# RMSNorm as two pipelined passes with Ln and Exp, and work moved to GpSimd, in a conditioned decoder block

**Profile.** One profiled execution on the slowest core, in us unless ns is written; L12 is line 12 of the kernel. 1 busy time (PEld: TensorE's weight loads), 2 busy tenths in 40 slices (PEclk: granted clock), 3 DMA queues, 4 the chain that ended last, 5 costly groups with the idle time before them and its releaser, 6 DMA issues.

```text
span 1219.4 us, 12961 instructions; the slowest of 8 cores (1208.2 to 1219.4 us)
## 1 busy us (share of the span) xinstructions
PE 994.4 (82%) x4312; PEld 435.8 (36%) x4400; DVE 517.4 (42%) x681; ACT 313.9 (26%) x464; POOL 58.4 (5%) x75
## 2 busy tenths in 40 slices
PE   1033799888799999999884899999999999999511
PEld 0010244333344444444331344444444444444100
DVE  2568682333376544444366422213522252256411
ACT  2074421333311222222046411111011101102344
POOL 0000000000000000000000000000000000000444
PEclk9986899998999999999997899999999999999765
DMA  9971392000423010110503011221112211110122
GB/s 264 285 233 38 114 282 50 1 1 1 70 35 70 1 26 10 35 35 13 92 1 70 1 35 35 40 46 37 35 29 41 53 27 27 30 23 1 69 104 103
DMA packets 17328, 74.99 MB, mean 61 GB/s; under 512 B 1520, under 2 KB 1776, under 8 KB 11120
## 3 DMA queue, kind: packets, MB, share of 16 engines
q0 software_dynamic: 4752, 31.56, 14.8%
q1 hardware_dynamic: 11472, 40.51, 10.0%
q10 hardware_dynamic: 1040, 2.10, 0.6%
HBM read 97.32 MB, written 8.39 MB: 87 GB/s over the span
## 4 chain that ended last, share of the span: by engine, by line
PE 71%; DVE 9%; ACT 8%; DMA 7%; issue 4%; POOL 1%; SPq 0%; ACTq 0%; DVEq 0%; POOLq 0%
PE ps L331 68%; ACT arena L310 6%; DMA arena<-wada 4%; DVE arena L394 3%; DVE arena L313 3%; DMA outT<-arena 2%; PE ps L391 2%; ACT L310 1%; DVE arena L423 1%; DVE arena L499 1%; DMA arena<-w 1%; POOL arena L313 1%; DVE arena L320 1%; DVE arena L317 0%; PE ps L472 0%
## 5 line engine op out<-in xcount | busy, mean ns | idle before, releaser
L331 PE MATMUL ps<-arena 128*128 128x512 bf16 x4189 | 944.4, 385 | 28.1 <-ACT arena L310 16.4
L331 PEld LDWEIGHTS ps<-arena 128*128 128x128 bf16 x4272 | 423.0, 99 | 546.5 <-issue 59.2
L313 DVE TENSOR_TENSOR arena<-ps,arena 128x512 bf16<-128x512 f32 (+1 forms) x156 | 107.6, 691 | 316.3 <-PE ps L331 240.3
L317 DVE SCALAR_TENSOR_TENSOR arena<-ps,arena 128x512 f32<-128x512 f32 (+1 forms) x208 | 153.5, 749 | 118.9 <-PE ps L331 75.2
L310 ACT ACTIVATE arena<-arena 128x512 bf16<-128x512 f32 (+2 forms) x213 | 142.8, 709 | 237.0 <-DVE arena L313 78.3
L391 PE MATMUL ps<-arena 128*128 128x512 bf16 x92 | 44.9, 516 | 162.4 <-ACT arena L310 160.8
L310 ACT ACTIVATE arena<-ps 128x512 f32<-128x512 f32 x108 | 64.2, 597 | 391.7 <-PE ps L331 335.9
L310 ACT ACTIVATE arena<-ps,arena 128x512 f32<-128x512 f32 x124 | 83.1, 686 | 227.6 <-PE ps L331 197.3
L313 DVE TENSOR_TENSOR arena<-arena 128x512 f32<-128x512 f32 (+3 forms) x130 | 87.3, 682 | 19.3 <-ACT arena L310 12.1
L394 DVE RECIPROCAL arena<-arena 128x512 f32<-128x512 f32 x12 | 40.2, 3353 | 95.3 <-ACT arena L310 95.3
L391 PEld LDWEIGHTS ps<-arena 128*128 128x128 bf16 x96 | 9.8, 102 | 197.1 <-issue 196.2
(11 more groups left out here) (14 smaller groups left out, 15.8 us busy)
## 6 DMA issues: line engine op xcount, KB each, us to landing
arena<-wada SPq DMA_DIRECT2D x24, 1024.0 KB, 13.7
arena<-w POOLq DMA_DIRECT2D x24, 1024.0 KB, 9.2
outT<-arena SPq DMA_DIRECT2D x32, 256.0 KB, 2.3
arena<-xT SPq DMA_DIRECT2D x3, 2048.0 KB, 25.3
arena<-wd POOLq DMA_DIRECT2D x8, 768.0 KB, 6.8
arena<-xT ACTq DMA_DIRECT2D x1, 2048.0 KB, 23.1
arena<-cb SPq DMA_DIRECT2D x1, 512.0 KB, 10.4
arena<-vecs SPq DMA_DIRECT2D x1, 128.0 KB, 3.0
```

The source lines that it names most:

```text
L313: sch.op(eng, lambda e: e.tensor_tensor(out=out, in0=in0, in1=in1, op=op), reads=reads, writes=writes)
L317: sch.op("dve", lambda e: e.scalar_tensor_tensor(out=out, in0=in0, scalar=scalar, in1=in1, op0=op0, op1=op1), reads=reads, writes=writes)
L331: fns.append(lambda e, lt=lt, rh=rh, i=i: e.matmul(bank[b], lhsT=lt, rhs=rh, start=(i == 0), stop=(i == n - 1)))
```

**Timings so far.**

| | before |
|---|---|
| time, two runs | 1220.31 and 1308.65 us (median 1264.48) |
| profiled execution, its own time | 1220.99 us |
| its span on the slowest core | 1219.4 us (cores 1208.2 to 1219.4) |
| TensorE busy | 994.4 us, 82% |
| VectorE / ScalarE / GpSimd busy | 517.4 / 313.9 / 58.4 us |
| TensorE waiting in L391 for ScalarE | 160.8 us, 44 waits |
| TensorE busy from 1144 to 1219 us | 20.94 of 75 us |

**Computes.**

```python
mod = silu(c) @ w_ada + b_ada
sh1, sc1, gt1, sh2, sc2, gt2 = split(mod, 6)
h = rmsnorm(x, norm1_g) * (1 + sc1) + sh1
conf_in, sc_in, gate_in = split(h @ w_in)
u_a, u_b = split(conf_in + b_glu, 2)
u = causal_dwconv(u_a * sigmoid(u_b), conf_dw_w) + conf_dw_b   # 31 taps
u = silu(layernorm(u, conf_ln_g, conf_ln_b))
y_a = u @ conf_w_out + conf_b_out
g_b, g_c, v = split(sc_in, 3)
y_b = (g_b * causal_dwconv(g_c * v, sc_dw_w)) @ sc_w_out       # 3 taps
ga, gb = split(sigmoid(gate_in + b_gate), 2)
x = x + gt1 * ((ga * y_a + gb * y_b) @ w_o)
h2 = rmsnorm(x, norm2_g) * (1 + sc2) + sh2
f_g, f_u = split(h2 @ w_gu, 2)
x = x + gt2 * ((silu(f_g) * f_u) @ w_down)
return rmsnorm(x, final_g)
# rmsnorm(x, g) = x * rsqrt(mean(x*x) + 1e-6) * g, over the 1024 channels
```

**Modification.**

`rms_norm` is split into `norm_stats` and `norm_apply`. The reciprocal square root is computed by two ScalarE functions (Ln, then Exp with scale -0.5) instead of Sqrt and a VectorE reciprocal, in the convolution's layer norm too; rstd has two buffers. Around w_o and the last down product `norm_pipeline` issues the statistics of range r-1 and then the application of range r-2 after the products of range r. The multiplications by rstd alternate between VectorE and GpSimd; in the final norm the even tiles are done by one VectorE operation, the odd ones by GpSimd and ScalarE. The diagonal matrices are built on GpSimd. Temporaries move by some addresses.

```diff
@@ -254,12 +254,13 @@
             t.sq = [bfap(M + base + i * 1024, TU) for i in range(2)]
             t.B_sq = [mbuf(tag + "sq%d" % i, base + i * 1024, 1024) for i in range(2)]
             t.sqv = f32ap(M + base + 2048, TU); t.B_sqv = mbuf(tag + "sqv", base + 2048, 2048)
-            t.rstd = f32ap(M + base + 4096, TU); t.B_rstd = mbuf(tag + "rstd", base + 4096, 2048)
-            t.tmp = [f32ap(M + base + 6144 + i * 2048, TU) for i in range(2)]
-            t.B_tmp = [mbuf(tag + "tmp%d" % i, base + 6144 + i * 2048, 2048) for i in range(2)]
+            t.rstd = [f32ap(M + base + 4096 + i * 2048, TU) for i in range(2)]
+            t.B_rstd = [mbuf(tag + "rstd%d" % i, base + 4096 + i * 2048, 2048) for i in range(2)]
+            t.tmp = [f32ap(M + base + 8192 + i * 2048, TU) for i in range(2)]
+            t.B_tmp = [mbuf(tag + "tmp%d" % i, base + 8192 + i * 2048, 2048) for i in range(2)]
             return t
 
-        NT_U = norm_temps(54528, "u")
+        NT_U = norm_temps(52480, "u")
         NT_N = norm_temps(93440, "n")
         otile_sem = [dsem("d_ot%d" % i) for i in range(2)]
         O_OT = 86016
@@ -382,29 +383,51 @@
                                                        op0=ALU.add, op1=ALU.mult), reads=[B_mod, B_vec], writes=[B_gm])
 
 
-        def rms_norm(r, mode):
+        def norm_stats(r, mode):
             t = NT_U if mode == 1 else NT_N
-            sq, B_sq, sqv, B_sqv, rstd, B_rstd, tmp, B_tmp = t.sq, t.B_sq, t.sqv, t.B_sqv, t.rstd, t.B_rstd, t.tmp, t.B_tmp
             for k in range(KD):
                 i = k % 2
-                ACT(sq[i], xs[:, k * S + r * TU: k * S + (r + 1) * TU], AF.Square, [B_xs[k][r]], [B_sq[i]])
-                sch.pe_group([lambda e, i=i, k=k: e.matmul(bank[6], lhsT=ones_d, rhs=sq[i], start=(k == 0), stop=(k == KD - 1))],
-                             reads=[B_sq[i], B_cst], writes=[B_bank[6]])
-            ACT(sqv, bank[6], AF.Sqrt, [B_bank[6], B_vec], [B_sqv], bias=vcol(C_EPSR))
-            sch.op("dve", lambda e: e.reciprocal(out=rstd, in_=sqv), reads=[B_sqv], writes=[B_rstd])
+                ACT(t.sq[i], xs[:, k * S + r * TU: k * S + (r + 1) * TU], AF.Square, [B_xs[k][r]], [t.B_sq[i]])
+                sch.pe_group([lambda e, i=i, k=k, t=t: e.matmul(bank[6], lhsT=ones_d, rhs=t.sq[i], start=(k == 0), stop=(k == KD - 1))],
+                             reads=[t.B_sq[i], B_cst], writes=[B_bank[6]])
+            ACT(t.sqv, bank[6], AF.Ln, [B_bank[6], B_vec], [t.B_sqv], bias=vcol(C_EPSR))
+            ACT(t.rstd[r % 2], t.sqv, AF.Exp, [t.B_sqv], [t.B_rstd[r % 2]], scale=-0.5)
+
+        def norm_apply(r, mode):
+            t = NT_U if mode == 1 else NT_N
+            rstd, B_rstd = t.rstd[r % 2], t.B_rstd[r % 2]
             for k in range(KD):
                 i = k % 2
+                eng = "dve" if i == 0 else "pool"
                 xk = xs[:, k * S + r * TU: k * S + (r + 1) * TU]
                 if mode == "final":
-                    TT(tmp[i], xk, rstd, ALU.mult, [B_xs[k][r], B_rstd], [B_tmp[i]], eng="pool")
-                    ACT(otile[i], tmp[i], AF.Identity, [B_tmp[i], B_vec], [B_ot[i]], scale=vcol(C_GF + k))
+                    if i == 0:
+                        STT(otile[i], xk, vcol(C_GF + k), rstd, ALU.mult, ALU.mult, [B_xs[k][r], B_rstd, B_vec], [B_ot[i]])
+                    else:
+                        TT(t.tmp[i], xk, rstd, ALU.mult, [B_xs[k][r], B_rstd], [t.B_tmp[i]], eng="pool")
+                        ACT(otile[i], t.tmp[i], AF.Identity, [t.B_tmp[i], B_vec], [B_ot[i]], scale=vcol(C_GF + k))
                     sch.dma("sp", otile_sem[i], lambda e, i=i, k=k: e.dma_start(out=outT3[:, k, R(r)], in_=otile[i]),
                             reads=[B_ot[i]])
                 else:
                     gcol, shcol = (0, 0) if mode == 1 else (8, 24)
-                    TT(tmp[i], xk, rstd, ALU.mult, [B_xs[k][r], B_rstd], [B_tmp[i]])
-                    ACT(hbuf[:, k * S + r * TU: k * S + (r + 1) * TU], tmp[i], AF.Identity, [B_tmp[i], B_gm, B_mod], [B_h[k][r]],
+                    TT(t.tmp[i], xk, rstd, ALU.mult, [B_xs[k][r], B_rstd], [t.B_tmp[i]], eng=eng)
+                    ACT(hbuf[:, k * S + r * TU: k * S + (r + 1) * TU], t.tmp[i], AF.Identity, [t.B_tmp[i], B_gm, B_mod], [B_h[k][r]],
                         bias=mod[:, shcol + k: shcol + k + 1], scale=gm[:, gcol + k: gcol + k + 1])
+
+        def rms_norm(r, mode):
+            norm_stats(r, mode)
+            norm_apply(r, mode)
+
+        def norm_pipeline(units_fn, mode):
+            units_fn(0)
+            for r in range(1, NR):
+                units_fn(r)
+                norm_stats(r - 1, mode)
+                if r >= 2:
+                    norm_apply(r - 2, mode)
+            norm_stats(NR - 1, mode)
+            norm_apply(NR - 2, mode)
+            norm_apply(NR - 1, mode)
 
         def checkpoint(n):
             if stop is not None and n == stop:
@@ -420,7 +443,7 @@
                 o3 = bass.AP(dj.tensor, dj.offset, [list(dj.ap[0]), [128, 31], [1, 128]])
                 i3 = bass.AP(ident.tensor, ident.offset, [list(ident.ap[0]), [0, 31], [1, 128]])
                 w3 = bass.AP(wj.tensor, wj.offset, [list(wj.ap[0]), [1, 31], [0, 128]])
-                sch.op("dve", lambda e, o3=o3, i3=i3, w3=w3: e.tensor_tensor(out=o3, in0=i3, in1=w3, op=ALU.mult),
+                sch.op("pool", lambda e, o3=o3, i3=i3, w3=w3: e.tensor_tensor(out=o3, in0=i3, in1=w3, op=ALU.mult),
                        reads=[B_cst, B_vec], writes=[B_diag[j]])
             checkpoint(1)
 
@@ -495,8 +518,8 @@
                 ACT(mean_sb, bank[6], AF.Identity, [B_bank[6]], [B_mean])
                 STT(sqv2, mean_sb, -1.0, mean_sb, ALU.mult, ALU.mult, [B_mean], [B_sqv2])
                 TT(sqv2, bank[7], sqv2, ALU.add, [B_bank[7], B_sqv2], [B_sqv2])
-                ACT(sqv2, sqv2, AF.Sqrt, [B_sqv2, B_vec], [B_sqv2], bias=vcol(C_EPSL))
-                sch.op("dve", lambda e: e.reciprocal(out=rstd2, in_=sqv2), reads=[B_sqv2], writes=[B_rstd2])
+                ACT(sqv2, sqv2, AF.Ln, [B_sqv2, B_vec], [B_sqv2], bias=vcol(C_EPSL))
+                ACT(rstd2, sqv2, AF.Exp, [B_sqv2], [B_rstd2], scale=-0.5)
                 for j in range(4):
                     i = j % 2
                     TT(t1[i], c32[:, j * TU:(j + 1) * TU], mean_sb, ALU.subtract, [B_c32[j], B_mean], [B_t1[i]])
@@ -585,11 +608,7 @@
                     xk = xs[:, m * S + r * TU: m * S + (r + 1) * TU]
                     STT(xk, bank[b], mod[:, 16 + m:17 + m], xk, ALU.mult, ALU.add, [B_bank[b], B_mod, B_xs[m][r]], [B_xs[m][r]])
 
-            wo_units(0)
-            for r in range(1, NR):
-                wo_units(r)
-                rms_norm(r - 1, 2)
-            rms_norm(NR - 1, 2)
+            norm_pipeline(wo_units, 2)
 
             checkpoint(6)
             ffn_slots = ["C", "D", "A", "B"]
@@ -648,12 +667,10 @@
                         for r in range(NR):
                             unit(m, r)
                 else:
-                    for r in range(NR):
+                    def last_units(r):
                         for m in range(KD):
                             unit(m, r)
-                        if r > 0:
-                            rms_norm(r - 1, "final")
-                    rms_norm(NR - 1, "final")
+                    norm_pipeline(last_units, "final")
 
             gu_stage(0)
             gu_stage(1)
```

**Effect.** The kernel now needs 2.2% less time.

The changed kernel takes 1194.93 us against 1222.4 us, a ratio of 0.9776 (95% interval 0.9758 to 0.9795); times here and below are medians of all runs, and disturbed runs, those on which one die's clock fell, are left out of the ratios. The profiled execution of the slowest core went from 1219.4 to 1191.9 us.

What follows compares the result with a forecast made beforehand. TensorE was taken to bound the kernel between the norms, and at the norms to wait for one chain through ScalarE. Terms -5 - 10 + 5 + 12, about +2 us from 1220 us; predicted 1219 us, range 1192 to 1241.

Steps and rivals of the forecast that it cites:

- The step that failed: All norms: Ln and Exp were taken to lie in different tables, costing a load of 1.28 us.
- the strongest way to the other side: Shared Ln/Exp table, 2.6 us off every norm; GpSimd matrices as fast as VectorE's, saving 12 us; near 1190 us; faster by over 2%: 0.17.
- 1 to 2 us a norm: Each norm: the small gain expected from replacing the 3.35 us reciprocal by Exp, about 0.7 us, and a table load.
- The convolution, forecast -5 us: Layer norm in the convolution: Exp in place of the reciprocal gains about 5 us over four ranges.
- The final norm, forecast -10 us: End: rounds of about 10.5 + 11 us instead of 24.3 us, last two applications in series; about 10 us less.
- The first norms, forecast +12 us: Start: four diagonal matrices at about 9.8 us on GpSimd, 4.29 on VectorE, delay TensorE's restart by about 12 us.
- The stage of w_o, forecast +5 us: Around w_o: pairs take 2.2 us for 1.7; last statistics and two applications precede the first Silu; restart about 5 us later.

**Why the change is 2.2% faster, and the forecast of 1219 us lay 24 us too high.**

**The main cause.** The reciprocal square root got shorter on the chain that TensorE waits for: an Exp of 0.63 us in place of a VectorE reciprocal of 3.35 us, with no table load more (19 loads in both kernels). Put into the old kernel by itself it gave 1174.1 us, a ratio of 0.958, more than the whole change (0.978). Taking it out of the convolution's layer norm alone put the changed kernel back to 0.994. Stage times here are medians over the eight cores of the profiled executions: by itself it took 12.2 us off the four norms at the start, 9.6 off the stage with norm 2 and 11.0 off the final norm, 2.4 to 3.0 us a norm and so about the 2.7 us by which the chain is shorter, but 18.0 us off the convolution, 4.5 us a range.

**The step that failed.** The forecast took Ln and Exp to lie in different tables, so that a load of 1.28 us would eat most of the saved reciprocal, and named one shared table only as the strongest way to the other side. No row of the old profile decided it, and it should have been looked up. The Trainium skill, "ScalarE: Activation LUTs", section "Table sets: the hidden batching unit", lists a set that holds both exp and ln, one load for the two. The trace agrees: Ln and Exp follow each other in one row of 1.44 us, and 19 loads stay 19. The forecast then counted what was left, 1 to 2 us a norm, for the four layer norms alone; the eight norms of the start and of norm 2 entered its sum with nothing, and no reason for that is given. Its terms add up to 1222 us, and it named 1219.

**Luck in the range.** The measured 1194.9 us lies inside the forecast's range of 1192 to 1241 us, but at the end where its rival stood (near 1190 us), and it gave faster by over 2% a chance of only 0.17. Of the rival's two conditions the shared table came true; the other, GpSimd building the matrices as fast as VectorE, did not (7.42 against 4.29 us). That the time came near the rival's is in part luck.

**The convolution, forecast -5 us, measured -18.7.** The forecast priced the chain and not TensorE's wait. The layer norm of a range runs while TensorE computes the first two tiles of the next, 13.6 us. Before, the chain overran them by 3.04 us; right behind the three waits of this kind the granted clock averaged 0.50 to 0.70, and 30 matmuls took 8.03 us for 6.87. The chain became 3.3 us shorter, just enough to fit. So from one range to the next TensorE gained 4.8, 4.6 and 6.1 us, more than the chain gave up, and 3.7 us ahead of the gates. With Sqrt and reciprocal back there alone, the wait of 3.05 us and the slow matmuls came back and the stage took 197.3 us again, for 178.6 in the changed kernel.

**The final norm, forecast -10 us, measured -16.9.** The forecast read the final norm of each range as statistics and then application in ScalarE's order, the application paced by its stores; the trace agrees in that the chain through the last two applications is one store after another. What it did not set apart is the shorter chain. Ln and Exp alone gave 11.0 of the 16.9; undoing only the pipelining gave 6.6 of them back, and the norm then took 87.3 us, as with Ln and Exp alone (86.6): doing half of the tiles by one VectorE operation brought nothing there that shows.

**The first norms, forecast +12 us, measured +5.5.** The forecast's term was the four diagonal matrices, at 9.8 us each on GpSimd; the measured one is a sum of terms with both signs. Ln and Exp alone took 12.2 us off, which the forecast had not set against the matrices. The matrices on GpSimd cost 9.5 us (142.1 against 132.6 with them on VectorE): 7.42 us each where the forecast had 9.8, but beside them VectorE's operations took up to 7.65 us where 1.23 and 0.69 are usual, which the forecast had not seen. The difference from there to Ln and Exp alone, 8.2 us, goes with the multiplications split between VectorE and GpSimd: 2.3 us a pair for 1.7 on four norms. The split was not run by itself, and the second rstd buffer and the moved addresses, which differ in this stage too, were not either.

**The stage of w_o, forecast +5 us, measured +3.0.** The forecast's mechanism is there, two applications ahead of the first Silu and slower pairs, but again it hides a gain of 9.6 us from Ln and Exp. The pipelining costs 8.4 us of it, shown by undoing it, and the rest, 4.2 us, goes with the split pairs by difference (505.6 against 501.4).

**Where the gain went.** By stages Ln and Exp are worth about 51 us (48.4 us in the time of the kernel that has them alone). The matrices on GpSimd give back 9.5, the split multiplications, by difference, about 12 (8.2 and 4.2), and the pipelining takes 6.6 off one end and adds 8.4 to the other: undoing it left 1192.0 us, no clear difference from 1194.9. Only Ln and Exp make the change faster as a whole.

**VectorE beside GpSimd.** The Trainium skill, "SBUF — State Buffer", section "SBUF: two separate sides", says that a VectorE operation with two SBUF inputs and a GpSimd operation that reads SBUF hold their shared ports for a whole instruction, the other being blocked. The trace agrees: operations of 0.69 and 1.23 us took 7.29 and 7.65 us beside GpSimd operations of 7.42 us, while one with an input in PSUM kept its 0.75 us. It goes the other way too: with the matrices back on VectorE, a GpSimd multiplication that started 0.6 us after them took 4.82 us for its usual 1.26.

**What to carry to other kernels.**

Price a shorter chain by the wait that it ends, not by its own length: where a chain just overruns the work above it, a few microseconds less can remove the wait and the low clock behind it (here 4.6 to 6.1 us for 3.3). Look up which functions share a table before you cost a chain on ScalarE. Long two-input operations on GpSimd are not free offloading while VectorE has two-input work from SBUF; and before pipelining by program order, read which instruction of the next stage comes to stand behind the moved one.

**What the runs showed of the hardware that was not expected.**

- A multiplication of bf16 tiles of 3968 elements took GpSimd 7.42 us, 1.87 ns an element, where fp32 tiles of 512 take 1.26 us, 2.47 ns an element.
- The stores of the final norm land in 2.2 to 2.5 us on most cores, but took 3.0 and 3.2 us on cores 6 and 7 in the run with Ln and Exp alone, some 10 us of the end, and 2.9 and 3.0 us on the same two cores in the run with Sqrt and the reciprocal back in the layer norm. Those two cores entered the final norm 1.1 and 0.9 us apart there, against 4.7 us apart in the kernel before, where their stores took 2.3 and 2.2 us. Being in step is not enough to explain it: in the kernel before, cores 0 and 1 entered it 0.2 us apart, and their stores took 2.4 us. The cause is open.
